# A decoder layer on one core: attention without zero padding, and the expert items in a new order

## The edit

Keys and values lose their zeros: scores use the 64 rows of their group, one matmul for both branches; the values use the 64 columns of their group. One softmax step now takes both branches. In an item, the one-hot weights are turned ahead of gate and up, the next rows are chosen behind the transposes of gate and up, into another PSUM bank, and turned after the first quarter of the down matmuls. Ahead of the first item, ScalarE writes the second half of `h2` only after the first chosen rows. The second half of gate and up, and the down weights, of the last expert come in separate pieces with semaphores of their own. Some filler transposes (`stay_busy`) are added around the router.

```diff
-    kz = at("kz", [P, 2, KV, T], o)
+    kz = at("kz", [P, 2, T], o)
-    vz = at("vz", [P, TT, 2, KV, P], o)
+    vz = at("vz", [P, TT, 2, P], o)
...
-        pool.memset(kz[:], 0.0).then_inc(S("nsa_z"), 1)
-        pool.memset(vz[:], 0.0).then_inc(S("nsa_z"), 1)
...
+    def att_scores(pe, n):
...
-        pe.matmul(px[m % 2][:, 0:2 * nk].rearrange("p (g k) -> p g k", g=2), pn[:, i, tt * P:(tt + 1) * P], kz[:, ty, :, 0:nk], start=True, stop=True).then_inc(S("att_scores"), 1)
+        for g in range(KV):
+            r = slice(g * HD, (g + 1) * HD)
+            mm = pe.matmul(px[g][:, 0:2 * nk].rearrange("p (y k) -> p y k", y=2), pn[r, i, tt * P:(tt + 1) * P], kz[r, :, 0:nk], start=True, stop=True)
...
-        for g in range(KV):
-            dve.tensor_scalar(sb[:, m % 2, g, 0:nk], sb[:, m % 2, g, 0:nk], am[:, m % 2, 6 + g:7 + g], None, ALU.mult).then_inc(S("att_p"), 1)
+        p3 = sbv(n)[:, :, :, 0:nk]
+        dve.tensor_tensor(p3, p3, am[:, n % 2, 3, :].rearrange("p (y g) -> p y g", y=2).unsqueeze(3).to_broadcast([P, 2, KV, nk]), ALU.mult).then_inc(S("att_p"), 1)
...
-                mm = pe.matmul(dst, vz[:, kt, ty, g, :], pt[:, g * 2 + kt, :], start=False,
+                r = slice(g * HD, (g + 1) * HD)
+                mm = pe.matmul(px[3][r, 0:P], vz[:, kt, ty, r], pt[:, g * 2 + kt, :], start=False,
...
-    for m in range(NAU + 4):
-        pos = AT0 + 2 * m
...
+    for n in range(AN):
+        pos = AT0 + 4 * n
+        put("pe", pos, att_scores, n)
+        put("dve", pos, att_soft1, n)
+        put("act", pos + LAG, att_exp, n)
+        put("dve", pos + SOFT, att_soft2, n)
+        for ty in range(2):
+            m = 2 * n + ty
+            put("pe", pos + SOFT + 1 + 2 * ty, att_turn, m)
+            put("dve", pos + SOFT + 1 + 2 * ty, att_pt, m)
+            put("pe", pos + SOFT + 3 + 2 * ty, att_pv, m)
...
-        with sp.Fori(3, NE) as e:
+        with sp.Fori(3, NE - 1) as e:
             expert(e, e)
+        expert(NE - 1, NE - 1, (0,))
+        sp.wait_ge(S("used3"), NE - 1)
+        expert_slot(NE - 1, 2)
+        expert_slot(NE - 1, 3, None, "last_second")
+        last = weight_runs(NE - 1, 2)
+        sp.wait_ge(S("down_done"), NE - 1)
+        sp.dma_start(RING[:, 4, :], last[:, 0:4096]).then_inc(S("pair2"), 16)
+        sp.dma_start(RING[:, 5, 0:2048], last[:, 4096:6144]).then_inc(S("last_third"), 16)
+        sp.dma_start(RING[:, 5, 2048:4096], last[:, 6144:8192]).then_inc(S("last_fourth"), 16)
...
-        for tt in range(TT):
+        def keep_rows(tt):
             act.activation(h2[:, tt, :].rearrange("p (c j q) -> p c j q", c=2, j=8), x_sb[:, tt, :].rearrange("p (c q j) -> p c j q", c=2, j=8),
                            ACT.Copy, scale=stat[:, 8 + tt:9 + tt]).then_inc(S("n2_x"), 1)
+        keep_rows(0)
...
-        act.activation(xg[:].rearrange("p (j q) -> p j q", j=4), pj[0][:, 0:512].rearrange("p (q j) -> p j q", j=4),
+        act.activation(xg[:].rearrange("p (j q) -> p j q", j=4), pj[1][:, 0:512].rearrange("p (q j) -> p j q", j=4),
                        ACT.Copy).then_inc(S("x_rows"), 1)
+        keep_rows(1)

         def item_act(n):
-            chosen_rows(n + 1)
             act.wait_ge(S("gt_turned"), n + 1)
             act.activation(sgm[:], px[1][:, 256:512].rearrange("p (h c) -> p h c", h=2)[:, :, 0:64], ACT.Sigmoid).then_inc(S("sig_done"), 1)
+            chosen_rows(n + 1)
...
-        stay_busy(pe, 24)
+        stay_busy(pe, 30)
...
+                elif s_ == 3 and peeled is None:
+                    pe.wait_ge(S("last_second"), ((n + 1) >> 5) * 16 + 1)
...
-            choose_rows(n + 1)
+            pe.wait_ge(S("summed"), (n + 1) * 8)
+            pe.wait_ge(S("w_ready"), n * 2 + 2)
+            for tt in range(TT):
+                mm = pe.transpose(pj[0][:, 512 + tt * P:512 + (tt + 1) * P], ohw[:, tt, :], C("ident"))
+            mm.then_inc(S("w_turned"), 1)
             pe.wait_ge(S("gu_ready"), n + 1)
             for h in range(2):
                 mm = pe.transpose(px[1][:, 256 + h * P:256 + (h + 1) * P], gu[:, h * P:(h + 1) * P], C("ident"))
             mm.then_inc(S("gt_turned"), 1)
...
-            turn_rows(n + 1)
+            choose_rows(n + 1)
             pe.wait_ge(S("act_ready"), n + 1)
             for f in range(4):
...
+                elif f >= 2 and peeled is None:
+                    pe.wait_ge(S("last_third" if f == 2 else "last_fourth"), ((n + 1) >> 5) * 16 + 1)
...
+                if f == 0:
+                    turn_rows(n + 1)
...
         choose_first_rows()
+        stay_busy(pe, 5, pj[0][:, 512:512 + P])
         turn_rows(0)
+        stay_busy(pe, 6, pj[0][:, 512:512 + P])
```

More of the change, by code:

```diff
@@ L162, in build_program @@
     o += 11 * K
-    kz = at("kz", [P, 2, KV, T], o)
+    kz = at("kz", [P, 2, T], o)
+    sb1 = at("sb1", [P, 2, 1024], o + 2 * K)
     wbuf = at("wbuf", [P, 4, T], o); o += 4 * K
-    vz = at("vz", [P, TT, 2, KV, P], o)
+    vz = at("vz", [P, TT, 2, P], o)
     zb0 = at("zb0", [P, 4, T], o); o += 4 * K
     ax = at("ax", [P, 2, 32, 16], o)
+    am = at("am", [P, 2, 4, 4], o)
     sq = at("sq", [P, 6, T], o)
@@ L172, in build_program @@
     STG = o - 3 * K
-    sb = at("sb", [P, 2, KV, T], o)
+    sb0 = at("sb0", [P, 2, KV * T], o)
     rr = at("rr", [P, 6, T], o)
@@ L228, in build_program @@
     SEQUENCES = {
-        "nsa_dve": [("nsa_sq", 1), ("nsa_ms", 3), ("nsa_qk", 5), ("cmp_in", 2), ("cmp_hidden", 4), ("cmp_u", 1), ("cmp_g", 1), ("cmp_v", 2), ("cmp_sq", 1), ("cmp_ms", 1), ("cmp_k", 2), ("cmp_sub", 1), ("cmp_p", 1), ("cmp_ptc", 1)],
+        "nsa_dve": [("nsa_sq", 1), ("nsa_ms", 3), ("nsa_qk", 3), ("cmp_in", 2), ("cmp_hidden", 4), ("cmp_u", 1), ("cmp_g", 1), ("cmp_v", 2), ("cmp_sq", 1), ("cmp_ms", 1), ("cmp_k", 2), ("cmp_sub", 1), ("cmp_p", 1), ("cmp_ptc", 1)],
         "nsa_pe": [("nsa_ss", 1), ("nsa_turned", 1), ("cmp_h", 2), ("cmp_kv", 1), ("cmp_ss", 1), ("cmp_scores", 1), ("cmp_pt", 1)],
@@ L273, in build_program @@
     csc = at("csc", [P, TT * P], PT_AT)
-    am = small("am", [P, 2, 8])
     zr = small("zr", [P, 8])
@@ L336, in build_program @@
     AT0 = CM + 31
+    SOFT = 3
     HG0 = AT0 + 38
@@ L694, in r_logit_pe, with stay_busy @@
             mm.then_inc(S("r_logit"), 1)
-    def stay_busy(pe, n):
+    def stay_busy(pe, n, place=None):
         for _ in range(n):
-            pe.transpose(pj[1][:, 0:P], C("ident"), C("ident"))
+            pe.transpose(pj[1][:, 0:P] if place is None else place, C("ident"), C("ident"))
     def rows_pe(pe):
@@ L761, in nsa_norm_dve3 @@
         for ty in range(2):
-            for g in range(KV):
-                r = slice(g * HD, (g + 1) * HD)
-                dve.scalar_tensor_tensor(kz[r, ty, g, :], pn[r, 6 + 2 * ty, :], ngain[r, 2 + ty:3 + ty], rr[r, 4 + ty, :], ALU.mult, ALU.mult).then_inc(S("nsa_qk"), 1)
-        dve.wait_ge(S("nsa_qk"), V("nsa_qk") + 5)
+            dve.scalar_tensor_tensor(kz[:, ty, :], pn[:, 6 + 2 * ty, :], ngain[:, 2 + ty:3 + ty], rr[:, 4 + ty, :], ALU.mult, ALU.mult).then_inc(S("nsa_qk"), 1)
+        dve.wait_ge(S("nsa_qk"), V("nsa_qk") + 3)
     def nsa_zero_pool(pool):
         pool.wait_ge(S("h_lo"), KT)
-        pool.memset(kz[:], 0.0).then_inc(S("nsa_z"), 1)
-        pool.memset(vz[:], 0.0).then_inc(S("nsa_z"), 1)
         pool.memset(kcz[:], 0.0).then_inc(S("nsa_z"), 1)
-        pool.wait_ge(S("nsa_z"), 3)
+        pool.wait_ge(S("nsa_z"), 1)
         pool.memset(zr[:], 0.0).then_inc(S("nsa_zero"), 1)
@@ L798, in nsa_turn_dve @@
                 link(ins)
-        for g in range(KV):
-            c = slice(g * HD, (g + 1) * HD)
-            link(dve.tensor_copy(vz[:, :, :, g, c].rearrange("p k y c -> p y k c"), v4[:, :, :, c]))
+        link(dve.tensor_copy(vz[:].rearrange("p k y c -> p y k c"), v4))
         dve.memset(vcb[:], 0.0).then_inc(S("cmp_in"), 1)
@@ L891, in cmp4_pe @@
         pe.wait_ge(S("cmp_k"), V("cmp_k") + 2)
-        pe.wait_ge(S("nsa_qk"), V("nsa_qk") + 5)
+        pe.wait_ge(S("nsa_qk"), V("nsa_qk") + 3)
         for tt in range(TT):
@@ L936, in build_program, with sbv @@
     NAU = len(AU)
-    def att_scores(pe, m):
-        tt, i, ty = AU[m]
+    AN = NAU // 2
+    def sbv(n):
+        t_ = sb0[:] if n % 2 == 0 else sb1[:, :, 0:KV * T]
+        return t_.rearrange("p y (g k) -> p y g k", g=KV)
+    def att_scores(pe, n):
+        tt, i, _ = AU[2 * n]
         nk = P * (tt + 1)
-        if m == 0:
+        if n == 0:
             pe.wait_ge(S("cmp_sub"), V("cmp_sub") + 1)
             pe.wait_ge(S("cmp_ms"), V("cmp_ms") + 1)
-        if m >= 2:
-            pe.wait_ge(S("att_s"), 2 * (m - 1))
-        pe.matmul(px[m % 2][:, 0:2 * nk].rearrange("p (g k) -> p g k", g=2), pn[:, i, tt * P:(tt + 1) * P], kz[:, ty, :, 0:nk], start=True, stop=True).then_inc(S("att_scores"), 1)
@@ L948, in att_soft1 @@
-    def att_soft1(dve, link, m):
-        tt, i, ty = AU[m]
+        else:
+            pe.wait_ge(S("att_s"), 2 * n)
+        for g in range(KV):
+            r = slice(g * HD, (g + 1) * HD)
```

(75 more changed lines are left out.)

2 lines of the change are left out of this document (removed).

## The program it belongs to

```python
sb = jnp.einsum('bgrqd,bgqkd->bgrqk', qb, kb) * scale - m * dist        # selected keys
pb = softmax(where(dist >= 0, sb, NEG)); o_slc = einsum('bgrqk,bgqkd->bgrqd', pb, vb)
...                                                                     # the window: same form, kw and vw
o = gates[0] * o_cmp + gates[1] * o_slc + gates[2] * o_win
...
x = x + hybrid_mixer(...)
h = rmsnorm(x, norm_ffn)
gu = jnp.einsum('nd,edf->nef', xt, w_gate_up[sl])                       # 2048 x 1024 for each expert
gate, up = jnp.split(gu, 2, axis=-1)
act = silu(gate) * up * combine[:, sl, None]
y = y + jnp.einsum('nef,efd->nd', act, w_down[sl])                      # 512 x 2048 for each expert
```

## Where the time went without the edit

| | |
|---|---|
| median of 3 runs | 1684.63 us (1684.53 to 1687.33) |
| profiled execution, its span | 1687.02 us, 1685.2 us |
| TensorE busy | 1361.3 us, 81% |
| GpSimd busy | 604.5 us, 36% |
| DMA moved | 546.81 MB, 537.53 MB read |
| 260 to 300 us: TensorE, VectorE, ScalarE, GpSimd busy | 40.00, 17.75, 18.45, 28.01 us |
| 340 to 380 us: the same | 37.74, 20.53, 19.74, 34.91 us |
| 380 to 420 us: the same | 39.02, 29.71, 14.21, 32.50 us |
| 745 to 760 us, 760 to 780 us: DMA share | 0.78, 0.78 |
| 780 to 1640 us: DMA share, rate | 1.00, 425 to 433 GB/s |
| 900 to 1600 us: TensorE busy | 462.08 of 700 us |
| 1600 to 1686 us: DMA reads end at about | 1665.3 us |
| L1734, 32 rows by 128, 512 columns | 256 instructions, 64.0 us busy, mean of one 623 ns |
| L1756, 128 by 32 columns, 256 columns streamed | 4000 instructions, 305.7 us busy, mean of one 468 ns |
| chain of the end: DMA, TensorE, VectorE | 41%, 50%, 4% |

### Profiler output for the unedited kernel

One profiled execution on the slowest core, in us unless ns is written; L12 is line 12 of the kernel. 1 busy time (PEld: TensorE's weight loads), 2 busy tenths in 40 slices (PEclk: granted clock), 3 DMA queues, 4 the chain that ended last, 5 costly groups with the idle time before them and its releaser, 6 DMA issues.

```text
span 1685.2 us, 26245 instructions
## 1 busy us (share of the span) xinstructions
PE 1361.3 (81%) x10746; PEld 886.3 (53%) x10746; DVE 587.9 (35%) x1090; ACT 510.2 (30%) x832; POOL 604.5 (36%) x468
## 2 busy tenths in 40 slices
PE   8999999999999999998676666667575666667674
PEld 8998887888887788874332222222232222222232
DVE  1561334457647534115323131222223131322322
ACT  5443554543463466433111110101011110101011
POOL 6876976687897898850000000000000000000000
PEclk9999999999999999999989788889989788888888
DMA  9844554544455498948999999999999999999996
GB/s 326 232 158 144 200 176 163 175 163 150 150 184 189 133 316 310 349 188 369 423 434 428 433 433 432 431 432 432 430 432 435 429 432 433 431 432 432 432 429 278
DMA packets 97989, 546.81 MB, mean 324 GB/s; under 512 B 20052, under 2 KB 22664, under 8 KB 84360
## 3 DMA queue, kind: packets, MB, share of 16 engines
q1 hardware_dynamic: 97672, 545.93, 80.8%
q10 hardware_dynamic: 256, 0.03, 0.0%
HBM read 537.53 MB, written 8.39 MB: 324 GB/s over the span
## 4 chain that ended last, share of the span: by engine, by line
PE 50%; DMA 41%; DVE 4%; ACT 2%; issue 1%; POOL 1%; SPq 1%; DVEq 0%; ACTq 0%
DMA ring<-in_w_gate_up 40%; PE pj L491 25%; PE px L1756 11%; PE pj L499 7%; PE px L1223 1%; DMA ring<-in_w_in 1%; POOL wr L455 1%; PE pj L1777 1%; DVE st L1237 1%; DVE zb L1189 1%; PE px L1016 1%; DVE wbuf L1158 1%; PE px L946 1%; PE px L819 0%; ACT h L1637 0%
## 5 line engine op out<-in xcount | busy, mean ns | idle before, releaser
L455 POOL TENSOR_TENSOR wr<-ring,wr 128x512 fp32r<-128x512 f32 (+1 forms) x458 | 600.7, 1337 | 140.1 <-ACT wr L450 134.6
L1756 PE MATMUL px<-ring,xt 128*32 128x256 f32 x4000 | 305.7, 468 | 215.9 <-DMA ring<-in_w_gate_up 208.2
L491 PE MATMUL pj<-wr,hr 128*128 128x512 f32 x1920 | 452.8, 393 | 0.8 <-issue 0.6
L491 PEld LDWEIGHTS pj<-wr,hr 128*128 128x128 f32 x1920 | 355.9, 188 | 77.9 <-issue 4.0
L450 ACT ACTIVATE wr<-ring 128x512 fp32r<-128x512 f32 (+1 forms) x464 | 278.8, 622 | 230.5 <-PE pj L491 165.6
L1756 PEld LDWEIGHTS px<-ring,xt 128*32 128x32 f32 x4000 | 144.1, 130 | 386.6 <-DMA ring<-in_w_gate_up 253.7
L1645 ACT ACTIVATE xg<-pj 128x512 f32<-128x512 f32 x32 | 19.1, 598 | 608.4 <-PE pj L1709 608.4
L1777 PE MATMUL pj<-ring,act_t 128*32 128x512 f32 x1024 | 141.9, 704 | 51.0 <-DVE act_t L1927 49.2
L1935 DVE TENSOR_TENSOR x_sb<-x_sb,px 128x512 f32<-128x512 f32 x128 | 84.7, 683 | 177.0 <-PE px L1734 177.0
L1921 DVE COPY gu<-px 128x256 f32<-128x256 f32 x32 | 13.6, 425 | 367.9 <-PE px L1756 367.9
L499 PE MATMUL pj<-hr,wr 128*128 128x256 f32 x1104 | 137.4, 284 | 3.4 <-POOL wr L455 2.0
(11 more groups left out here) (346 smaller groups left out, 988.4 us busy)
## 6 DMA issues: line engine op xcount, KB each, us to landing
ring<-in_w_gate_up SPq DMA_DIRECT2D x59, 4096.0 KB, 23.7
ring<-in_w_down SPq DMA_DIRECT2D x31, 4096.0 KB, 23.8
ring<-in_w_in SPq DMA_DIRECT2D x41, 2048.0 KB, 8.0
ring<-in_w_out SPq DMA_DIRECT2D x8, 2048.0 KB, 9.3
ring<-in_w_gate_up SPq DMA_DIRECT2D x7, 2048.0 KB, 7.2
ring<-in_w_branch SPq DMA_DIRECT2D x8, 1024.0 KB, 7.1
gsb<-gates_d SPq DMA_DIRECT2D x12, 512.0 KB, 6.6
ring<-in_w_branch SPq DMA_DIRECT2D x8, 512.0 KB, 6.4
```

Of the source, the lines that this page charges most:

```text
L455: e.tensor_tensor(half(lo), src, half(hi).bitcast(F32), ALU.subtract).then_inc(S(done), 1)
L491: mm = pe.matmul(bank[:, tt * 512:(tt + 1) * 512], a_(ah, tt), wu[wh], start=first and n == 0, stop=last and n == 2)
L1756: mm = pe.matmul(px[1][c * 32:(c + 1) * 32, 0:256], xt[:, j, s_ * 32:(s_ + 1) * 32], cols[:, :, c % 2 * 2:c % 2 * 2 + 2], start=s_ == 0 an ...
```

## Forecast, written ahead of the run

TensorE was taken to bound the kernel until about 745 us and the DMA from 780 us on. 1684.6 - 9.5 - 1.8 - 4 = 1669.3 us; predicted 1669.5 us, between 1664 and 1677.

## On the chip

Run time stayed within half a per cent, down by 0.49%.

| | before | after |
|---|---|---|
| median of 10 runs each | 1687.01 us (1684.53 to 1694.0) | 1679.41 us (1677.68 to 1681.46) |
| ratio, 95% interval | | 0.9951 (0.9939 to 0.9962) |
| profiled execution, its span | 1687.02, 1685.2 us | 1679.82, 1678.0 us |

The change makes the kernel 7.6 us (by the ratio 8.3 us) faster: the direction was forecast, but only half of the size, and 1679.41 us lies above the range of 1664 to 1677.

What follows compares the result with a forecast made beforehand.

Steps and rivals of the forecast that it cites:

- attention: Attention, TensorE-bound: packed value and score matmuls halve about 25 us, saving 12, less 2 to 3 for waits: 9.5 us.
- start of the items: Ahead of item 0: copying half the rows later frees VectorE for xt 1.1 us earlier, perhaps 1.8 with a better clock.
- last item: End of kernel: slot 2 multiplied while slot 3 arrives saves 3.3 us, choosing rows leaves the chain; 4 us taken.
- The row that I leaned on: Attention evidence: L1734, matmuls of 32 rows, starts one in 0.25 us though each lasts 623 ns, so parts overlap.
- The rival: Attention: doubled softmax steps make TensorE wait some 3 us in each of 8 groups, 24 us, ending at 1693; slower 0.04.
- A better clock: Start of the items: would raise the gain from 1.1 us to perhaps 1.8.
- The steps on gate and up and on choosing rows: Last item: slot 2 multiplied while slot 3 arrives, 3.3 us off; choosing rows (1.76 us) leaves the chain, mostly replaced by turning.

## Afterwards

### Why the prediction was right in direction and wrong in size

The forecast was 1684.6 - 9.5 (attention) - 1.8 (start of the items) - 4 (last item) = 1669.3 us. Measured in the traces, in the same terms: -2.8, -4.2, -4.1 and +1.9 for an output that the forecast did not touch, together -9.2. The profiled stream of weights was 1.7 us slower besides, by no part of the change, and the first score matmul came 0.2 us later, which leaves the 7.2 us between the profiled spans. Between the medians it is 7.6 us (1687.01 and 1679.41 us, ratio 0.9951, 0.9939 to 0.9962, or 6.4 to 10.3 us).

**The attention, forecast 9.5 us, measured 2.8: the step that failed.** It said that value and score matmuls on 64 columns or 64 rows run in pairs, so that half of their 25 us goes, less 2 to 3 us for waits. The 25 us were too much to begin with: they are busy time over count (0.137 and 0.51 us), which counts the end of the last matmul of each run, while the matmuls started 0.11 and 0.43 us apart, 21 us in all, so that half is 10.4. The pairs do run side by side: they start 0.007 us apart, and the busy time of values and scores fell from 26.3 to 16.1 us. But the stretch from the first score to the recurrence fell only from 159.05 to 156.23 us, and not for waits, of which these matmuls have none. Each time TensorE goes from one shape of tile to another it loses about 0.16 us: four transposes, not changed themselves, take 0.58 us instead of 0.44 once they stand between packed matmuls. The changed kernel has six such places in each of 8 groups (one group is one head for 128 queries), 48 in all and some 7.6 us. What shows it is the undoing of one packing at a time: with the value matmuls on 128 columns again (32 changes of shape fewer, twice the columns to stream) the stretch grew by 0.86 us, not by the 4.5 us by which the line's busy time grew, and with the scores on 128 rows again (16 changes fewer) by 2.05 us, not 5.7. In these two the attention's values are wrong, and only the time up to the recurrence is read, from one run each. The attention part alone on the kernel before took 1684.57 us beside 1687.52 (0.9988, 0.9973 to 1.0002). The row that I leaned on, matmuls of 32 rows starting every 0.25 us, is of 8 matmuls in one go with no other shape among them, and so cannot show this. That a change of shape costs time agrees with the Trainium skill, "TensorEngine Tiling (Array Packing)", section "Key Properties", by which changing the tiling mode, unlike changing the tile, drains TensorE. The traces show the lost time at just these places, and not what the engine does in it.

**The rival, TensorE waiting some 3 us in each group for the doubled softmax, did not happen:** no wait of TensorE for the softmax shows in the trace of the changed kernel, and packed groups of 128 keys are 13.49 us long against 13.39.

**The start of the items, forecast 1.8, measured 4.2: a second step that missed, the other way.** From the last router matmul to the moment when 370 MB of weights are still to land it took 52.04 us and takes 47.85 (47.8 to 47.9 in all five profiles with all of this part of the change). The moved copy of rows gave the 1.1 us that VectorE's chain allowed: 12.22 to 11.14 us from the router to item 0. "A better clock" was put at 0.7 and was 1.6: gate and up of item 0 took 7.47 us at a granted clock of 1.00 (the 2.4 GHz level) against 9.08 at a mean of 0.81, between the two levels of 1.2 and 2.4 GHz, and without the added filler transposes they took 9.08 again and the 370 MB point came at 49.41 us. The other 1.5 us were put at nothing, because the DMA was held to be full from 780 us on whatever the items do. It was not quite: from 785 to 800 us it moved 393 GB/s before and 430 after. Before, it was 10.06 us from the end of gate and up of item 0 to the load that its down matmuls release, and now it is 7.24, with the rows of the next item turned inside down and no longer ahead of it. That this order is the cause is read from the traces; no run puts it back alone. How much reaches the end hides in the stream itself, which takes 857.9 to 861.5 us for the last 370 MB in the eight profiles.

**The last item, forecast 4, measured 4.1, for another reason than half of the argument.** The steps on gate and up and on choosing rows hold, but they only brought TensorE to the weights: what ends the last item now is the landing of the last 1 MB, with 0.95 us from the last packet to the last down matmul, where it was 5.08. The loads in pieces carry 3.4 us of it: with them whole again that distance is 4.34 us and the kernel takes 1683.24 us. The order within the item gives the other 0.7. Also, the last weights end at 1667.57 in the trace of before, not at 1665.3 as I read from slices in which one late DMA engine of 16 hardly shows.

**That nothing else moves was assumed without being said, and cost 1.9 us.** The output takes 8.85 us instead of 6.90 from its first transfer. A second 16 KB piece of instructions is loaded in the middle of it, and one DMA engine then ends alone, some 1.9 us behind the others. With the 23 added filler transposes taken out there is one such piece, ahead of the output, and the output takes 6.86 us; with the last loads whole it stays at 8.50. The main cause of the measured outcome is thus: changes of tile shape leave 2.8 of the attention's 10.4 us, where 9.5 were forecast, and an output with a load of instructions inside it takes 1.9 longer, while the last item gives its 4.1 and the start of the full DMA stream 4.2.

### What to carry to other kernels

Count the changes of tile shape before packing small matmuls between large ones: here each cost about 0.16 us, so groups with 256 keys, eight packed value instructions in a run, became 0.7 us shorter (15.52 to 14.80) and those with 128 keys, four in a run, 0.1 us longer. Put what is packed together, in long runs of one shape. At the end of a kernel that the DMA bounds, load the last tensors in the pieces in which they are used, and compare the end of the last packet, not a mean share, with the first use. At the start of such a stream, look at what releases each buffer for the first time: a stream that is full on average can still have a gap there.

### What the runs showed of the hardware

- A change between full, 64-column and 64-row tiles cost 0.14 us (values) to 0.2 us (scores) each; two matmuls of one packed shape did run at once (started 0.007 us apart; 96 value instructions busy 8.8 us instead of 13.3). A change straight between the two packed shapes cost as much as one with the full shape (first start 0.20 us behind the last).
- Instructions are loaded in pieces of 16 KB, by DMA like data. In all five kernels where a second one fell into the output, it took 8.5 to 8.85 us instead of 6.9, with one DMA engine writing alone at the end; with 23 transposes fewer far ahead the second piece was gone and the output took 6.86. That the piece holds that one engine up, and that the transposes shift where a piece begins, is argued, not shown. The Trainium skill, "Advanced Engine Details and Errata", section "ISA Cache", gives lines of 16 KB, or 256 instructions, which fits the packets seen here.
- With the 30 + 6 + 5 + 6 fillers of the changed kernel the granted clock stayed at 1.00 from 757 to 785 us; with 24 it was 1.00 up to 765 us, where TensorE then stood idle between short bursts, and 0.83 in the next 10 us.
- The 16 DMA engines of one 4 MB load at the end of a full stream ended 2.8 us apart (1664.8 to 1667.57 us), and the same 370 MB took 857.9 to 861.5 us in eight profiles.
